# One program region per layer instead of one per stage, in a two-layer diffusion block with attention, Hyena and PEER

**Profiler page.** The page is one execution under the profiler, slowest core; times in us unless marked ns, Lnnn a source line. Parts: engine busy times, 40 slices in busy tenths (PEclk is TensorE's granted clock), DMA queues, the critical chain, the costliest instruction groups (busy, mean ns, idle before and its releaser), DMA issues. The chain is left out here.

```text
span 3321.2 us, 36463 instructions
## 1 busy us (share of the span) xinstructions
PE 2267.4 (68%) x13236; PEld 1183.0 (36%) x13236; DVE 1996.6 (60%) x4957; ACT 890.2 (27%) x2054; POOL 1347.9 (41%) x905
## 2 busy tenths in 40 slices
PE   5999899877755555655565555489887575556555
PEld 3577577675411111111111111258687441111111
DVE  2334811356577787777777776534514667778765
ACT  1212732213222222222222221222632232222221
POOL 1213043414544444444444544133164354454442
PEclk7999999998877677678777877699998797767777
DMA  7812012316899999999999999372133599999997
GB/s 271 315 44 102 14 64 89 127 53 263 332 421 421 421 421 421 421 421 421 421 419 414 421 420 419 155 293 102 39 127 133 193 354 421 421 421 421 421 421 300
DMA packets 140361, 978.02 MB, mean 294 GB/s; under 512 B 18065, under 2 KB 19123, under 8 KB 23701
## 3 DMA queue, kind: packets, MB, share of 16 engines
q0 software_dynamic: 110592, 805.36, 58.9%
q1 hardware_dynamic: 26576, 169.29, 13.7%
q10 hardware_dynamic: 3012, 1.04, 0.1%
HBM read 974.48 MB, written 1.15 MB: 294 GB/s over the span
## 5 line engine op out<-in xcount | busy, mean ns | idle before, releaser
L1705 PE MATMUL ps<-arena 64*64 64x512 f32 x6144 | 1088.2, 840 | 825.0 <-ACT arena L1457 823.5
L1395 POOL DMA_INDIRECT arena<-in_peer_rows,arena x768 | 900.6, 1173 | 1038.2 <-PE ps L1705 936.4
L1593 DVE SCALAR_TENSOR_TENSOR arena<-arena 128x1024 f32<-128x1024 f32 x768 | 939.5, 1231 | 390.7 <-DMA arena<-in_peer_rows,arena 389.3
L1705 PEld LDWEIGHTS ps<-arena 64*64 64x64 f32 x6144 | 251.8, 172 | 1632.9 <-ACT arena L1457 1331.2
L637 POOL TENSOR_TENSOR mixer_w_low<-arena,mixer_w_high 128x2048 fp32r<-128x2048 f32 x66 | 308.8, 4678 | 507.7 <-ACT mixer_w_high L658 507.6
L1457 ACT ACTIVATE arena<-ident,arena 128x64 f32<-128x64 f32 x768 | 225.3, 340 | 416.1 <-DVE arena L1618 416.1
L1486 ACT ACTIVATE arena<-arena 128x2 f32<-128x2 f32 x384 | 78.0, 203 | 946.5 <-DVE arena L1593 945.9
L358 PE MATMUL ps<-mixer_h_high,mixer_w_high 128*128 128x512 f32 (+1 forms) x704 | 151.6, 359 | 29.7 <-PEq L235 19.8
L1618 DVE TENSOR_TENSOR arena<-arena 128x2 f32<-128x2 f32 x384 | 81.3, 212 | 141.4 <-ACT arena L1486 133.5
L658 ACT ACTIVATE mixer_w_high<-arena 128x2048 fp32r<-128x2048 f32 x66 | 125.8, 1906 | 90.9 <-PEq L1005 90.9
L358 PE MATMUL ps<-mixer_h_low,mixer_w_high 128*128 128x512 f32 (+1 forms) x704 | 140.7, 343 | 0.0
(11 more groups left out here) (224 smaller groups left out, 3024.7 us busy)
## 6 DMA issues: line engine op xcount, KB each, us to landing
arena<-in_w_in SPq DMA_DIRECT2D x54, 1024.0 KB, 4.9
arena<-in_w_ada SPq DMA_DIRECT2D x48, 1024.0 KB, 8.2
arena<-in_peer_w_q SPq DMA_DIRECT2D x16, 1024.0 KB, 5.6
arena<-in_peer_rows,arena POOLq DMA_INDIRECT x768, 22.5
arena<-in_w_out SPq DMA_DIRECT2D x8, 1024.0 KB, 4.7
arena<-mod SPq DMA_DIRECT2D x12, 512.0 KB, 5.8
arena<-in_na_bias SPq DMA_DIRECT2D x2, 2048.0 KB, 9.5
arena<-in_w_br_a SPq DMA_DIRECT2D x4, 1024.0 KB, 4.8
```

What stands on the lines that cost most here:

```text
L1395: pool.indirect_dma_start(out=rows[buf_of(n)], out_offset=None, in_=table, in_offset=bass.IndirectOffsetOnAxis(ap=idx[:, t % 2, s:s + 1], ...
L1593: dve.scalar_tensor_tensor(out=rows[b][:, 0:D], in0=rows[b][:, 0:D], scalar=1.0, in1=h2[:, t, :], op0=ALU.mult, op1=ALU.mult, accum_out=ac ...
L1705: ins = pe.matmul(acc(t)[side, bank, :], diag[own, n % ND, :], rows[b][own, D + half * 512:D + (half + 1) * 512], start=n % SLOTS == 0, st ...
```

**Starting point.**

| what | value |
|---|---|
| time, median of 3 (lowest to highest) | 3329.7 us (3327.36 to 3332.28) |
| the profiled execution: its own time, its span | 3323.0 us, 3321.2 us |
| granted TensorE clock, mean of the span | 0.826 |
| busy: TensorE products, VectorE, GpSimd, ScalarE | 68%, 60%, 41%, 27% |
| share of the 16 DMA engines: gathers, other transfers | 58.9%, 13.7% |

**Computes.**

```python
for l in range(DEPTH):
    need_ctx = l < DEPTH - 1
    mod   = silu(c)     @ w_ada[l] + b_ada[l]        # sh1, sc1, g1, sh2, sc2, g2 for x
    mod_c = silu(c_ctx) @ w_ada[l] + b_ada[l]        # the same for ctx
    h  = x   * (1 + sc1)  + sh1                      # stage 1: modulation
    hc = ctx * (1 + csc1) + csh1
    y, yc = mixer_sublayer(h, hc, need_ctx, ...)     # stage 2: h @ w_in, two attentions, Hyena, gates, w_out
    x = layer_norm(ALPHA * x + g1 * y, ln1_g, ln1_b)
    h = x * (1 + sc2) + sh2                          # still stage 2: what the third stage reads
    x = layer_norm(ALPHA * x + g2 * peer(h, ...), ln2_g, ln2_b)   # stage 3: peer
    # layer 0 does the last three lines for ctx too

def peer(h, w_q, sub_keys, u_tab, v_tab):
    q = h @ w_q                                      # 8 heads x 2 x 128
    s = q . sub_keys;  idx, best = top 16 of the sums of two top 16
    g = softmax(best)
    a = gelu(h . u_tab[idx])                         # 128 gathered rows of u for each row of h
    return sum((a * g) * v_tab[idx])                 # and 128 gathered rows of v
```

**Modification.** The `Block` is opened once for each layer, around the three stages, and each stage adds its instructions to it. Each engine's stream then runs on from one stage into the next, and the two meetings inside a layer are gone. GpSimd gets one more wait, for its own last low part of `h`, ahead of the first thing it writes in `mixer`. All else in the diff is indentation; shown without it:

```diff
@@ program
             with own:
-                shared = {**S, "sem": stage_sem, "own": own}
-                for stage in (modulation, mixer, peer):
-                    stage(l, shared)
+                with nc.Block() as block:
+                    shared = {**S, "sem": stage_sem, "own": own, "block": block}
+                    for stage in (modulation, mixer, peer):
+                        stage(l, shared)
             if l != DEPTH - 1:
                 nc.clear_and_free_semaphores(sems)
                 nc.all_engine_barrier()
@@ modulation
-    with nc.Block() as block:
+    block = S["block"]
+
@@ mixer, gpsimd
+        pool.wait_ge(S["h_low"], KT)
         pool.memset(hid[HID:HID + 1, 3, :], 1.0).then_inc(ones_row, 1)
         pool.wait_ge(ones_row, 1)
```

More of the change, by code:

```diff
@@ new lines, in modulation, with _, load @@
+    block = S["block"]
+    @block.sync
+    def _(sp):
+        def load(k):
+            sp.dma_start(ada_w[k], a["w_ada"][l, k].rearrange("p (j n) -> p j n", j=ADA_COLS)).then_inc(chunk_in[k], 16)
+        if l == 0:
+            for k in range(4):
+                load(k)
+            sp.dma_start(x[:, 0:2, :], a["x"][0].rearrange("(t p) d -> p t d", p=P)).then_inc(x_in, 16)
+            sp.dma_start(x[:, 2:4, :], a["ctx"][0].rearrange("(t p) d -> p t d", p=P)).then_inc(ctx_in, 16)
+            for k in range(4, KT):
+                load(k)
+        for i in range(2):
+            sp.dma_start(raw[:, i].rearrange("p k n -> p (k n)"), a["w_in"][l, X0 // SC + i]).then_inc(raw_in, 16)
+        if l == 0:
+            for j in range(ADA_COLS):
+                sp.wait_ge(ada_added, j + 1)
+                sp.dma_start(mod[:, j * BC:(j + 1) * BC], brow[32 * j:32 * j + 2, :]).then_inc(first_stored, 16)
+            sp.wait_ge(first_stored, 16 * ADA_COLS)
+            vectors_in(sp)
+        sp.wait_ge(modc_in, 64)
@@ new lines, in _ @@
+    @block.vector
+    def _(dve):
+        if l == 0:
+            dve.wait_ge(sig_ready, 1)
+            dve.tensor_tensor(csilu[:], cin, csig, ALU.mult).then_inc(silu_ready, 1)
+            dve.wait_ge(brow_in, 16 * ADA_COLS)
+            dve.wait_ge(ada_ready, 1)
+            for j in range(ADA_COLS):
+                ada_add_bias(dve, S, brow, 0, ADA_BANK, j).then_inc(ada_added, 1)
+        for i in range(2):
+            dve.wait_ge(high_ready, i + 1)
+            dve.tensor_tensor(w_parts[i][1][:], raw[:, i].rearrange("p k n -> p (k n)"), w_parts[i][0][:].bitcast(f32),
+                              ALU.subtract).then_inc(low_ready, 1)
+        dve.wait_ge(modc_in, 64)
+        for k in range(KT):
+            dve.wait_ge(xt_ps, k + 1)
+            for s in range(2):
+                ins = dve.tensor_scalar(hT[:, k, s * TX:(s + 1) * TX], ps[:, xt_bank(k), s * TX:(s + 1) * TX],
+                                        modc[:, 0, s, k:k + 1], modc[:, 1, s, k:k + 1], ALU.mult, ALU.add)
+            ins.then_inc(h_raw, 1)
@@ new lines, in _, with ada, turned @@
+    @block.tensor
+    def _(pe):
+        def ada(k):
+            pe.wait_ge(chunk_in[k], 16)
+            last = ada_rounds(pe, S, ada_w[k], ADA_BANK, k)
+            if k == KT - 1:
+                last.then_inc(ada_ready, 1)
+        def turned(k):
+            if k >= XT_BANKS:
+                pe.wait_ge(h_raw, k - XT_BANKS + 1)
+            for t in range(NT):
+                last = pe.transpose(ps[:, xt_bank(k), t * P:(t + 1) * P], x[:, t, k:D:KT], ident[:])
+            last.then_inc(xt_ps, 1)
+        if l == 0:
+            pe.wait_ge(silu_ready, 1)
+            for k in range(4):
+                ada(k)
+            pe.wait_ge(x_in, 16)
+            pe.wait_ge(ctx_in, 16)
+        for k in range(XT_BANKS):
+            turned(k)
+        if l == 0:
+            for k in range(4, KT):
+                ada(k)
+        turned(XT_BANKS)
@@ new lines, in mixer, with _, load, chunks @@
+    block = S["block"]
+    @block.sync
+    def _(sp):
+        def load(i):
+            if i >= AHEAD + 2:
+                sp.wait_ge(low_ready, i - 1 - AHEAD)
+            kind, c0 = blocks[i]
+            if kind == "out":
+                src = a["w_out"][l, c0 // SC]
+            elif kind == "in":
+                src = a["w_in"][l, c0 // SC]
+            else:
+                br, c0 = c0
+                src = a[("w_br_a", "w_br_b", "w_br_c")[br]][l, c0 // (2 * SC)]
+            sp.dma_start(raw[:, i % 2].rearrange("p k n -> p (k n)"), src).then_inc(raw_in[i % 2], 16)
+        mod = S["scratch"]["mod"][l]
+        def chunks(c0, c1):
+            for c in range(c0, c1):
+                if c >= NB:
+                    sp.wait_ge(ada_used, c - NB + 1)
+                layer, r = ROUNDS[c // KT]
+                sp.dma_start(ada_w[c % NB], a["w_ada"][layer, KT * r + c % KT].rearrange("p (j n) -> p j n", j=ADA_COLS)
+                             ).then_inc(chunk_in[c % NB], 16)
+        def store(n):
+            sp.wait_ge(ada_added, ADA_COLS * (n + 1))
+            layer, r = ROUNDS[n]
+            for j in range(ADA_COLS):
+                c0 = (ADA_COLS * r + j) * BC
+                sp.dma_start(S["scratch"]["mod"][layer][:, c0:c0 + BC], brows[n][32 * j:32 * j + 2, :]
+                             ).then_inc(mod_stored, 16)
+        sp.wait_ge(S["first_low"], 2)
+        load(AHEAD)
+        load(AHEAD + 1)
+        chunks(0, 3)
+        for n, (layer, r) in enumerate(ROUNDS):
+            for j in range(ADA_COLS):
+                c0 = (ADA_COLS * r + j) * BC
+                sp.dma_start(brows[n][32 * j:32 * j + 2, :], a["b_ada"][layer, c0:c0 + BC].partition_broadcast(2)
+                             ).then_inc(brow_in, 16)
+        sp.dma_start(dec, a["k_decay"]).then_inc(tables_in, 16)
+        chunks(3, 5)
+        load(AHEAD + 2)
+        chunks(5, 9)
+        sp.dma_start(FF, a["k_fwd"]).then_inc(tables_in, 16)
+        load(AHEAD + 3)
+        chunks(9, 13)
+        load(AHEAD + 4)
+        chunks(13, 17 if need_ctx else 16)
+        store(0)
+        sp.dma_start(F, a["k_fwd"][:, 0:4:2, 0:FREQ_TILES, :]).then_inc(dft_in, 16)
+        sp.dma_start(G, a["k_inv"]).then_inc(dft_in, 16)
+        load(AHEAD + 5)
+        if need_ctx:
+            chunks(17, 20)
+        store(1)
+        if need_ctx:
+            chunks(20, 21)
+            load(AHEAD + 6)
+            chunks(21, N_CHUNKS)
+            store(2)
+        for i in range(AHEAD + (7 if need_ctx else 6), N_PROJ):
+            load(i)
+        sp.wait_ge(mod_stored, 16 * len(ROUNDS) * ADA_COLS)
+        sp.wait_ge(hy_done, NS)
+        sp.dma_start(bias.rearrange("p h q k -> p (h q k)"), a["na_bias"][l]).then_inc(bias_in, 16)
+        for i in range(N_PROJ, N_MAIN):
+            load(i)
+        sp.wait_ge(o_ready, len(pairs))
+        for s in range(NS):
+            sp.dma_start(g1[:, s, :], mod[s, 2 * D:3 * D].partition_broadcast(P)).then_inc(vec_in, 16)
+        sp.dma_start(ln_g, a["ln1_g"][l].partition_broadcast(P)).then_inc(vec_in, 16)
+        sp.dma_start(ln_b, a["ln1_b"][l].partition_broadcast(P)).then_inc(vec_in, 16)
+        for i in range(N_MAIN, N_MAIN + 2):
+            load(i)
+        for i in range(N_MAIN + 2, N_BLOCKS):
+            load(i)
+        sp.wait_ge(merged, 3 * KT)
+        for s in range(NS):
+            sp.dma_start(mod2[0][:, s, :], mod[s, 4 * D:5 * D].partition_broadcast(P)).then_inc(mod2_in, 16)
+            sp.dma_start(mod2[1][:, s, :], mod[s, 3 * D:4 * D].partition_broadcast(P)).then_inc(mod2_in, 16)
@@ new lines, in block_low, with _, low @@
+    def block_low(pool, low, i):
+        pool.wait_ge(high_ready, i + 1 - AHEAD)
+        low(parts_of(i)[1][:], raw[:, i % 2].rearrange("p k n -> p (k n)"), parts_of(i)[0][:], low_ready)
+    @block.gpsimd
+    def _(pool):
+        def low(dst, whole, high, sem_):
+            pool.tensor_tensor(dst, whole, high.bitcast(f32), ALU.subtract).then_inc(sem_, 1)
+        pool.wait_ge(S["h_low"], KT)
+        pool.memset(hid[HID:HID + 1, 3, :], 1.0).then_inc(ones_row, 1)
+        pool.wait_ge(ones_row, 1)
+        for i in range(AHEAD, N_PROJ + 2):
+            block_low(pool, low, i)
+        for n in range(3):
+            pool.wait_ge(y_high, n + 1)
+            low(y_parts[n][1][:], ys[n], y_parts[n][0][:], y_low)
+        for i in range(N_PROJ + 2, N_MAIN - 1):
+            block_low(pool, low, i)
+        for i in range(N_MAIN - 1, N_BLOCKS):
+            block_low(pool, low, i)
@@ new lines, in _, with arrives, before, done_with @@
+    @block.tensor
+    def _(pe):
+        def arrives(i):
+            def before(n):
+                if i >= AHEAD and n != 1:
+                    pe.wait_ge(low_ready if n else high_ready, i + 1 - AHEAD)
+                if i < AHEAD:
+                    if n == 0:
+                        pe.wait_ge(S["first_high"], i + 1)
+                        pe.wait_ge(S["h_high"], KT)
+                    elif n == 1:
+                        pe.wait_ge(S["first_low"], i + 1)
+                    else:
+                        pe.wait_ge(S["h_low"], KT)
```

(339 more changed lines are left out.)

1495 lines of the change are left out of this document (544 added, 951 removed).

**Effect.** New time over old: 0.9953, so close to no change.

| kernel | median (lowest to highest) | ratio to the kernel before, 95% interval |
|---|---|---|
| before | 3328.7 us (3324.5 to 3333.0) | |
| one region per layer | 3311.7 us (3309.6 to 3317.9) | 0.9953 [0.9941, 0.9964] |

The account below looks back on a forecast made before the run. Where the change acts, short serial chains at four seams between stages were taken to bound the kernel; 8.0 + 7.6 + 6.9 = 22.5 us, plus perhaps 1 us from earlier mixer weight loads, gave 3306 us, range 3297 to 3316.

Parts of the forecast that it names:

- a seam that gives only half: At the seams between stages: a case the range 3297 to 3316 us allows for, beside fewer DMA waits.
- What a seam gives reaches the end: After each seam: TensorE (mixer) and the gathers (peer) set the work, so time saved there should reach the kernel's end.
- Modulation into mixer: First product needs only high parts of h; without waiting for GpSimd's low parts it starts 4.0 us earlier per layer, 8.0 us.
- Mixer into peer: w_q load, most transposes and copies move under VectorE's normalisation; first query product 7.6 us earlier in layer 0, 6.9 in layer 1.
- About 1 us from earlier weight loads in the mixer: Mixer weight loads start some 10 us sooner, which may save 1 us of waits.
- The feared way to the other side: First part of peer: earlier w_q worsens its order with queries and gathers, costing 30 us, leaving 3337 us; slower overall 0.03.

**Why the prediction was right in its mechanism, and too high in two terms.**

The forecast was 3306 us, 22.5 us from four seams between stages and about 1 us from earlier loads; measured were 3311.7 us against 3328.7 us, by the ratio 15.6 us less. Faster, and inside the forecast range of 3297 to 3316 us, but about two thirds of the sum. That the time fell inside the range is owed to its allowance for a seam that gives only half; what took that half was not foreseen. A seam is here the stretch in which one stage hands over to the next; h and h2 are the inputs of the mixer and of the peer stage, w_q the weights of the peer stage's queries, and each of them is split into a high and a low part.

- **The main cause: the next stage's chain starts while the last one's ends.** It is the removed waiting, not the smaller number of regions. With one region per layer, but with semaphores that let the next stage start only where the meetings had let it, the kernel took 3324.7 us, 4.3 us less than before (ratio 0.9987, interval 0.9978 to 0.9996); so some 11 of 15.6 us are the overlap. The meetings in themselves cost 0.35 to 0.48 us each, some 1.7 us in sum in the traces.
- **What a seam gives reaches the end.** This step held. The mixer, with TensorE nearly always busy, and the gathers, with the DMA engines busy 90% or more, start earlier by what the seams give. With only modulation and mixer in one region the kernel saved 9.7 us, with only mixer and peer 7.3 us, and in the changed kernel and four variants of it the sum of the seams in the trace (14.6 us for the change) lies inside the interval of the measured saving.
- **Modulation into mixer, forecast 4.0 us in each layer.** Right: the seams are 3.6 and 4.1 us shorter. The first mixer product needs only the high parts of h and starts 0.14 us behind the last of them instead of 4.08 us; GpSimd's low parts are ready before the third product asks for them in layer 0, and make it wait 0.18 us in layer 1.
- **Mixer into peer, forecast 7.6 and 6.9 us.** This is the step that failed: measured were 3.1 and 3.8 us, 7.7 us less in sum. The forecast moved the load of w_q and all behind it under VectorE's last layer norm and took that norm's length from the trace of before. But behind the load comes GpSimd's split of w_q, and while GpSimd runs it, VectorE's 128x1024 multiply or add with both operands in SBUF takes 3.24 us instead of 1.22 us: twice in layer 0, once in layer 1, 6.1 us straight on the chain to the last h2. With the split held back until the last h2, these operations took 1.22 us, the two seams gave 7.1 and 5.8 us, and the kernel took 3307.0 us (ratio 0.9931, interval 0.9917 to 0.9944). That run also excludes the other suspect, the transfers of w_q, which went out as early in it as in the changed kernel. The Trainium skill states this of the two engines (GPSIMD Engine Reference, Specifications): GpSimd shares its SBUF interfaces with VectorE and contends with VectorE's instructions that have two inputs in SBUF. The trace agrees, with 3.24 us against 1.22 us.
- **The trace of the kernel before already held the sign.** In the last stage of layer 1 an operation of 128x2 elements with both operands in SBUF takes 2.35 us when it begins just behind such a split on GpSimd, ends with it, and takes 0.16 us six microseconds later. Timeline of the kernel before (start, duration, engine, line):

```profile
2651.77 2.41 POOL L1368 TENSOR_TENSOR w_low_p<-arena,w_high_p 128x1024 fp32r<-128x1024 f32 x1
2651.86 2.35 DVE L1618 TENSOR_TENSOR arena<-arena 128x2 f32<-128x2 f32 x1
...
2657.79 0.16 DVE L1618 TENSOR_TENSOR arena<-arena 128x2 f32<-128x2 f32 x1
```

- **The remaining 1.6 us of that step** (0.5 us in layer 0, 1.1 us in layer 1) lie behind the last h2: 4.1 and 4.7 us to the first query instead of the 3.5 and 3.6 us forecast. The transposes of the keys, which stand ahead of the first query, wait for four low parts of h2. In layer 1 four are all there are, so the wait includes the last tile's own transposes and copies, and TensorE, idle for 12 us before, does these at the lower of its two clocks: the last tile's eight transposes take 1.97 us, where the first tile's eight took 1.04 us in the stretch before. Windows of the changed kernel, layer 1 (busy time and count of each engine, TensorE first, in the first line with two output products beside the eight transposes; then granted clock, DMA share, GB/s):

```profile
2571.70:2572.80 1.10, 1.04 (x10) 0.80 (x8) 0.83 (x1) 0.00 (x0) 0.00 (x0) 1.00 0.00 0
2584.64:2586.70 2.06, 1.97 (x8) 1.57 (x8) 1.56 (x3) 0.65 (x2) 0.00 (x0) 0.50 0.02 4
```

- **About 1 us from earlier weight loads in the mixer** is the second term that was too high, and did not show. The loads of layer 0 did go out 11.6 us sooner (45.45 in place of 57.05 us from the start of the span), but from its first product to the last layer norm the mixer took 641.1 us before and 642.5 us after in layer 0, 429.9 and 430.8 us in layer 1.
- **The feared way to the other side**, a worse order of w_q loads, queries and gathers at the start of the last stage, did not come as a loss of 30 us. The last stage of layer 1, from the first query to the store, took 719.5 us in the profiled execution before, 722.9 us after, and 720.0 to 725.1 us in the four variants; that of layer 0, to VectorE's last operation, 1399.7 us before, 1402.4 us after, and 1399.6 to 1400.4 us in the variants. Whether 2 or 3 us of this are given back is open: one execution of each can't tell, and the measured saving is no smaller than the seams.

**What to carry to other kernels.**

A meeting of all engines between stages costs little by itself, here under 0.5 us; what it costs is read from the chain at the seam: when the next stage's first operand is ready, and when its first instruction starts. When work moves forward, its helpers move with it: list what every engine will newly run beside the chain, and look for pairs of GpSimd and VectorE on operands in SBUF, since a split that nobody waits for can lengthen the very operations that all wait for. Then hold such a helper back to just behind the chain: here one wait more made the kernel some 6 us faster by the seams (7.4 us by the two ratios, each uncertain by some 4 us).

**What the runs showed of the hardware.**

The collision was not in the forecast. VectorE's 128x1024 operation on two SBUF operands takes 1.22 us alone and 3.24 us beside GpSimd's 128x1024 subtraction, which itself goes from 2.35 us (4.69 for two) to 2.90 us (5.80 for two) where two of each ran against each other, so the four operations take 6.87 us, little less than one after the other. A small operation that begins just behind the large one waits it out: in the kernel before, VectorE's 128x2 multiply on two SBUF operands took 2.35 us beside GpSimd's 2.41 us, and 0.16 us without it. VectorE's subtractions with one operand in PSUM are not touched: eight took 4.88 us with GpSimd idle in the changed kernel, and 4.88 us with GpSimd busy from 705.63 to 710.32 in the kernel with the later split.
